# A five-layer transformer in split float32: gate and up products with 512 moving columns

### What is the reference?

```python
def swiglu(h, w_gu, w_down):                      # layers 1 to 4, FF = 2816
    g, u = jnp.split(h @ w_gu, 2, axis=-1)
    return (jax.nn.silu(g) * u) @ w_down

# layer 5
u = depthwise_conv_centred(hn @ w_up[layer], conv_w[layer], conv_b[layer])   # 3 taps
val, gate = jnp.split(u, 2, axis=-1)
h = h + gate2 * ((jax.nn.silu(gate) * val) @ w_down[layer])
```

### Which lines change?

The high and low activations of one chunk now lie side by side in one tile `hboth`. In gate and up, the high half of a weight tile is loaded once and multiplied with both, 512 columns, into one whole bank (first half: high part, second half: low part); the low half of the weights follows with 256 columns into the first half. A unit takes two banks where it took one. ScalarE copies the second half to SBUF and VectorE adds the first, and the gate and the convolution read that sum. The last down block moves from bank 2 to bank 7. The places of the new operations, and of the convolution's, in the fixed orders of ScalarE and VectorE are in the diff. The down product and the other projections stay as they were.

```diff
@@ -147,8 +147,8 @@
         acc = sb("acc", [P, 2, 512])
         X = sb("X", [P, C, S])
         XN = sb("XN", [P, C, S])
-        hhi = sb("hhi", [P, C, S], F32R)
-        hlo = sb("hlo", [P, C, S], F32R)
+        hboth = sb("hboth", [P, C, 2, S], F32R)
+        hhi, hlo = hboth[:, :, 0, :], hboth[:, :, 1, :]
         QT = sb("QT", [P, 8, S])
         KT = sb("KT", [P, 8, S])
         SCR = sb("SCR", [P, 6, 512])
...
@@ -267,7 +269,19 @@
         def down_bank(c):
-            return bank[4 + c // 2][:, S * (c % 2):S * (c % 2) + S] if c < C - 1 else bank[2][:, 0:S]
+            return bank[4 + c // 2][:, S * (c % 2):S * (c % 2) + S]
+        def ffn_bank(b, t):
+            return bank[2 * b + t]
+        def ffn_part(b, part):
+            return PS[:, 2 * b:2 * b + 2, S * part:S * part + S]
+        def ffn_sum(b):
+            return SCR[:, 4 + b, :]
         def out_bank(i, t):
...
@@ -1256,29 +1270,37 @@
                 f = plan.uffn[l]
+                def conv_centre(h, s_, add=0):
+                    act.wait_ge((g_sum, u_sum)[h], STEPS * l + s_ + 1 + 2 * add)
+                    if not (isinstance(add, int) and s_ == 0):
+                        act.wait_ge(a32_done, STEPS * l + s_ + 2 * add)
+                    for t in range(2):
+                        w = PAR_AT["conv"] + 16 * s_ + 8 * h + 4 * t
+                        dst = SCR[:, h, 256 * t:256 * t + 256]
+                        e = act.activation(dst, ffn_sum(h)[:, 256 * t:256 * t + 256], ACT.Identity,
+                                           scale=PAR[:, bass.ds(w + 1 + 32 * add, 1)], bias=PAR[:, bass.ds(w + 3 + 32 * add, 1)])
+                    e.then_inc(cv_act, 1)
                 def ffn_gate(s_, add=0):
                     first = isinstance(add, int)
                     if kind == "b2":
-                        for h in range(2):
-                            act.wait_ge(pe_unit, (f if s_ == 0 else f + 2 + 3 * (s_ - 1)) + h + 1 + 6 * add)
-                            if not (first and s_ == 0):
-                                act.wait_ge(a32_done, STEPS * l + s_ + 2 * add)
-                            for t in range(2):
-                                w = PAR_AT["conv"] + 16 * s_ + 8 * h + 4 * t
-                                dst = SCR[:, h, 256 * t:256 * t + 256]
-                                e = act.activation(dst, bank[h][:, 256 * t:256 * t + 256], ACT.Identity,
-                                                   scale=PAR[:, bass.ds(w + 1 + 32 * add, 1)], bias=PAR[:, bass.ds(w + 3 + 32 * add, 1)])
-                            e.then_inc(cv_act, 1)
                         act.wait_ge(cv_vec, 8 * s_ + 4 + 16 * add)
                         src = SCR[:, 0, :]
                     else:
-                        act.wait_ge(pe_unit, (f if s_ == 0 else f + 2 + 3 * (s_ - 1)) + 1 + 6 * add)
+                        act.wait_ge(g_sum, STEPS * l + s_ + 1 + 2 * add)
                         if not (first and s_ == 0):
                             act.wait_ge(a32_done, STEPS * l + s_ + 2 * add)
-                        src = bank[0][:]
+                        src = ffn_sum(0)
                     act.activation(SCR[:, 2, :], src, ACT.Silu).then_inc(sg_done, 1)
+                def part_copy(b, s_, add=0):
+                    act.wait_ge(pe_unit, (f if s_ == 0 else f + 2 + 3 * (s_ - 1)) + b + 1 + 6 * add)
+                    if not (isinstance(add, int) and s_ == 0):
+                        act.wait_ge(a32_done, STEPS * l + s_ + 2 * add)
+                    act.activation(two(ffn_sum(b)), ffn_part(b, 1), ACT.Copy).then_inc((g_part, u_part)[b], 1)
                 def ffn_hi(s_, add=0):
                     act.wait_ge(a32_done, STEPS * l + s_ + 1 + 2 * add)
...
@@ -1288,7 +1310,12 @@
                 if more_b2(l):
                     act.wait_ge(c_in_s, 32)
                     act.activation(CB[:], CB[:], ACT.Silu).then_inc(c_act, 1)
+                part_copy(0, 0)
+                part_copy(1, 0)
                 hi(f + 2)
+                if kind == "b2":
+                    conv_centre(0, 0)
+                    conv_centre(1, 0)
                 ffn_gate(0)
                 hi(f + 3)
                 ffn_hi(0)
...
@@ -1296,8 +1323,16 @@
                     for st in range(2):
                         hi(f + 4 + 3 * st, add=i)
                         hi(f + 5 + 3 * st, add=i)
-                        ffn_gate(1 + st, add=i)
+                        part_copy(0, 1 + st, add=i)
+                        if kind == "b2":
+                            conv_centre(0, 1 + st, add=i)
+                        else:
+                            ffn_gate(1 + st, add=i)
+                        part_copy(1, 1 + st, add=i)
                         hi(f + 6 + 3 * st, add=i)
+                        if kind == "b2":
+                            conv_centre(1, 1 + st, add=i)
+                            ffn_gate(1 + st, add=i)
                         ffn_hi(1 + st, add=i)
                 if l + 1 < L:
                     hi(plan.uin[l + 1] + 1)
...
@@ -1738,27 +1773,34 @@
                 more = l + 1 < L
                 a0 = LOOP_ADA[l]
+                def parts_add(b, s_, add=0):
+                    v.wait_ge((g_part, u_part)[b], STEPS * l + s_ + 1 + 2 * add)
+                    v.tensor_tensor(two(ffn_sum(b)), ffn_part(b, 0), two(ffn_sum(b)), ALU.add).then_inc((g_sum, u_sum)[b], 1)
+                def conv_sides(h, s_, add=0):
+                    v.wait_ge(cv_act, 2 * s_ + h + 1 + 4 * add)
+                    b = two(ffn_sum(h))
+                    d = two(SCR[:, h, :])
+                    base = 8 * s_ + 4 * h + 16 * add
+                    for tap in range(2):
+                        for t in range(2):
+                            w = PAR_AT["conv"] + 16 * s_ + 8 * h + 4 * t + (0 if tap == 0 else 2) + 32 * add
+                            src = b[:, t, 0:S - 1] if tap == 0 else b[:, t, 1:S]
+                            dst = d[:, t, 1:S] if tap == 0 else d[:, t, 0:S - 1]
+                            if tap:
+                                v.wait_ge(cv_vec, base + 1 + t)
+                            v.scalar_tensor_tensor(out=dst, in0=src, scalar=PAR[:, bass.ds(w, 1)], in1=dst, op0=ALU.mult, op1=ALU.add).then_inc(cv_vec, 1)
                 def ffn_act(s_, add=0):
                     if kind == "b2":
-                        for h in range(2):
-                            v.wait_ge(cv_act, 2 * s_ + h + 1 + 4 * add)
-                            b = two(bank[h][:])
-                            d = two(SCR[:, h, :])
-                            base = 8 * s_ + 4 * h + 16 * add
-                            for tap in range(2):
-                                for t in range(2):
-                                    w = PAR_AT["conv"] + 16 * s_ + 8 * h + 4 * t + (0 if tap == 0 else 2) + 32 * add
-                                    src = b[:, t, 0:S - 1] if tap == 0 else b[:, t, 1:S]
-                                    dst = d[:, t, 1:S] if tap == 0 else d[:, t, 0:S - 1]
-                                    if tap:
-                                        v.wait_ge(cv_vec, base + 1 + t)
-                                    v.scalar_tensor_tensor(out=dst, in0=src, scalar=PAR[:, bass.ds(w, 1)], in1=dst, op0=ALU.mult, op1=ALU.add).then_inc(cv_vec, 1)
                         v.wait_ge(cv_vec, 8 * s_ + 8 + 16 * add)
                         val = SCR[:, 1, :]
                     else:
-                        v.wait_ge(pe_unit, (f if s_ == 0 else f + 2 + 3 * (s_ - 1)) + 2 + 6 * add)
-                        val = bank[1][:]
+                        v.wait_ge(u_sum, STEPS * l + s_ + 1 + 2 * add)
+                        val = ffn_sum(1)
                     v.wait_ge(sg_done, STEPS * l + s_ + 1 + 2 * add)
                     if not (isinstance(add, int) and s_ == 0):
                         v.wait_ge(alo_done, STEPS * l + s_ + 2 * add)
...
@@ -1770,10 +1812,16 @@
                     v.tensor_tensor(alo[:, s_ % 2, :], SCR[:, 3, :], ahi[:, s_ % 2, :].bitcast(F32), ALU.subtract).then_inc(alo_done, 1)
                 lo(f + 2)
+                parts_add(0, 0)
                 if more_b2(l):
                     v.wait_ge(c_act, 2)
                 if more:
                     ada_sum(a0, 0, a0 % 2)
+                if kind == "b2":
+                    conv_sides(0, 0)
+                parts_add(1, 0)
+                if kind == "b2":
+                    conv_sides(1, 0)
                 ffn_act(0)
                 lo(f + 3)
                 act_lo(0)
...
@@ -1785,19 +1833,25 @@
                         if more:
                             ada_sum(a0 + 1 + st + 2 * i, 0, (a0 + 1 + st) % 2)
                         lo(f + 5 + 3 * st, add=i)
+                        parts_add(0, 1 + st, add=i)
                         if more:
                             ada_sum(a0 + 1 + st + 2 * i, 1, (a0 + 1 + st) % 2)
-                        ffn_act(1 + st, add=i)
+                        if kind == "b2":
```

(60 more changed lines are left out.)

### Where does the old version spend its time?

How to read it: one execution, slowest core, us unless ns; L and a number is a source line. 1 busy time by engine, 2 the same in 40 slices (tenths; PEclk the granted TensorE clock), 3 DMA queues, 4 the chain that set the end, 5 groups by cost and what they waited for, 6 DMA issues and landing times.

```text
span 1674.7 us, 30829 instructions
## 1 busy us (share of the span) xinstructions
PE 1591.7 (95%) x12553; PEld 1504.4 (90%) x12553; DVE 1213.3 (72%) x1629; ACT 791.8 (47%) x1042; POOL 87.0 (5%) x105
## 2 busy tenths in 40 slices
PE   2878999999999999999999999979999999999998
PEld 1857999999989999988899999769999989889998
DVE  6897877778368777864587777848777777676665
ACT  3444443356354334554454335545443467654543
POOL 0041000001000000011000000110000002300000
PEclk8989999999999999999999999999999999999999
DMA  9755787855246888563458884515978744345550
GB/s 391 304 218 178 307 317 292 314 191 199 89 201 263 333 305 311 213 227 105 151 226 333 320 305 171 214 76 198 367 293 321 265 155 160 113 163 187 189 175 26
DMA packets 54219, 383.75 MB, mean 229 GB/s; under 512 B 6256, under 2 KB 6512, under 8 KB 8448
## 3 DMA queue, kind: packets, MB, share of 16 engines
q1 hardware_dynamic: 50400, 363.75, 57.8%
q0 software_dynamic: 3744, 18.94, 3.1%
HBM read 378.47 MB, written 4.19 MB: 229 GB/s over the span
## 4 chain that ended last, share of the span: by engine, by line
PE 84%; DVE 9%; DMA 3%; ACT 2%; issue 1%; POOL 1%; SPq 0%; DVEq 0%; ACTq 0%
PE PS L1820 68%; PE PS L1841 4%; DVE wlo L1319 3%; PE PS L1962 2%; DMA CST<-cst_in 1%; DMA adar<-ada 1%; PE PS L1887 1%; PE PS L1988 1%; PE PS L1851 1%; ACT whi L922 1%; DVE adar L1337 1%; PE PS L2009 1%; DVE NM L1489 1%; DMA raw<-ada 1%; DVE SCR L1483 1%
## 5 line engine op out<-in xcount | busy, mean ns | idle before, releaser
L1820 PE MATMUL PS<-hhi,whi 128*128 128x256 f32 x2496 | 719.5, 288 | 5.2 <-DVE hlo L555 2.4
L1319 DVE TENSOR_TENSOR wlo<-raw,whi 128x2048 fp32r<-128x2048 f32 x234 | 537.0, 2295 | 245.9 <-ACT whi L922 245.6
L1820 PE MATMUL PS<-hlo,whi 128*128 128x256 f32 x2496 | 712.3, 285 | 0.0
L1820 PE MATMUL PS<-hhi,wlo 128*128 128x256 f32 x2496 | 711.6, 285 | 0.0
L922 ACT ACTIVATE whi<-raw 128x2048 fp32r<-128x2048 f32 x234 | 447.0, 1911 | 479.7 <-PE PS L1820 474.1
L1820 PEld LDWEIGHTS PS<-hhi,whi 128*128 128x128 f32 x2496 | 485.4, 194 | 15.8 <-issue 10.8
L1820 PEld LDWEIGHTS PS<-hlo,whi 128*128 128x128 f32 x2496 | 485.6, 195 | 1.3 <-issue 1.2
L1820 PEld LDWEIGHTS PS<-hhi,wlo 128*128 128x128 f32 x2496 | 485.3, 194 | 0.0
L1337 DVE CUSTOM_DVE_ANT_0 adar<-adar,CB 128x1024 f32<-128x1024 f32 x232 | 277.0, 1234 | 9.1 <-DMA adar<-ada 9.0
L1820 PE MATMUL PS<-ahi,whi 128*128 128x256 f32 x968 | 274.5, 284 | 1.1 <-DVE alo L1770 1.1
L1820 PE MATMUL PS<-alo,whi 128*128 128x256 f32 x968 | 273.9, 283 | 0.0
(11 more groups left out here) (228 smaller groups left out, 1416.4 us busy)
## 6 DMA issues: line engine op xcount, KB each, us to landing
raw<-weights SPq DMA_DIRECT2D x234, 1024.0 KB, 6.3
adar<-ada SPq DMA_DIRECT2D x104, 1024.0 KB, 5.7
adar<-ada POOLq DMA_DIRECT2D x12, 1024.0 KB, 6.6
raw<-ada SPq DMA_DIRECT2D x4, 1024.0 KB, 15.2
bias_rows<-acc POOLq DMA_DIRECT2D x12, 256.0 KB, 3.4
adar<-bias_rows POOLq DMA_DIRECT2D x8, 256.0 KB, 3.1
CST<-cst_in SPq DMA_DIRECT2D x1, 1128.0 KB, 22.7
CB<-c_in SPq DMA_DIRECT2D x2, 512.0 KB, 4.5
```

What stands on the lines that cost most here:

```text
L1319: v.tensor_tensor(wlo[:, u % CV, :], raw[:, u % RAW, :], whi[:, u % CV, :].bitcast(F32), ALU.subtract).then_inc(lo_done, 1)
L1820: m = pe.matmul(o, w(a), h(b), start=first and k_ == 0, stop=last and k_ == 2, skip_group_check=True)
```

### How fast was the old version?

| | before |
|---|---|
| median of 3 runs | 1675.81 us (1675.65 to 1680.83) |
| profiled execution: time, span | 1676.81 us, 1674.7 us |
| PE matmul busy | 1591.7 us (95%), 12553 matmuls |
| PE weight load busy | 1504.4 us (90%), 12553 loads |
| VectorE busy | 1213.3 us (72%) |
| ScalarE busy | 791.8 us (47%) |
| mean granted TensorE clock | 0.982 |

### Did it help?

The kernel now needs 1.9% more time.

| | before | after |
|---|---|---|
| median of four runs | 1676.2 us (1675.65 to 1680.83) | 1710.77 us (1702.07 to 1712.72) |
| profiled span | 1674.7 us | 1709.4 us |
| matmuls | 12553 | 10808 |
| PE weight load busy | 1504.4 us | 1425.9 us |
| VectorE busy, ScalarE busy | 1213.3, 791.8 us | 1280.8, 857.8 us |

The ratio to before is 1.0189, with a 95% interval from 1.0163 to 1.0216: the kernel became slower, by some 32 us by this ratio. The medians differ by 34.6 us and the two profiled spans by 34.7.

What follows compares the result with a forecast made beforehand. The prediction took TensorE to bound the feed-forward parts. From 1676 us it subtracted 38 for wide matmuls and added 30 for layer starts and the down product, giving 1668 us, range 1650 to 1688.

Steps and rivals of the forecast that it cites:

- the gain of the wide matmuls: Feed-forward trios: about 1740 of them change, 38 us gained, estimated, within 18 to 68 us.
- the starts and ends of the feed-forward parts: Each layer's feed-forward part: 28 us lost at five starts, 2 us for down-product chunk 6 released with chunk 7.
- TensorE is never idle within the steps: Feed-forward parts: TensorE bounds them and never idles, with matmul starts following each other at 0.120 us.
- A tile's three matmuls, 0.359 us, would take 0.337 us: Gate and up tiles: a trio of 0.359 us becomes about 0.337 us, with 0.320 and 0.349 as bounds.
- the surcharge: Each 256-column matmul: about 0.013 us beyond its columns, taken as a weight load that 256 columns don't cover.
- some surcharge stays: Neighbouring 512-column matmuls: 0.23 us apart where columns alone take 0.213, so part of the extra remains.
- TensorE (PE) idle for 4.2 us more at each layer's start: Pair's end to next gate: copy, split, subtraction and addition take 5.5 us, where zero matmuls filled 1.3 us.
- The half clock behind it costs 1.4 us: After each layer-start idle: clock at 0.50, as seen after 0.97 us idle, costs 1.4 us more.
- 28 us for five starts, 2 for the down product's last bank: Layer starts: 5.5 us each, 28 in all; down product: 2 us because chunk 6 is released with chunk 7.
- the waiting for the next up unit: Layer starts: a little waiting, given no size of its own, included in the 5.5 us per layer.
- Copies and additions cost nothing within the steps: Within the steps: VectorE and ScalarE keep slack, so their additions and copies cost nothing.
- Nothing outside the feed-forward parts: Rest of the kernel, mixers included: the forecast sum has no term for any change there.
- a slower case: Every matmul carries the surcharge: trios save 0.010 to 0.013 us, about 20 us, starts cost 30: 1686 us; no separate chance.

### Why was the prediction wrong?

The prediction was 1668 us, within 1650 to 1688, with faster as the likelier outcome; the time is 1710.77 us, outside that range. Two of its terms carry most of the miss: the gain of the wide matmuls was put at 38 us and measured 10.7, and the starts and ends of the feed-forward parts were put at 30 us and measured 40.0. The main cause of the measured outcome is the start of each layer's feed-forward part. There ScalarE splits the weights of the second step only behind two copies that wait for the first step's products. Moving that split back ahead of the copies, one line, brought the changed kernel to 1676.8 us, 1.0003 of the kernel before (0.9986 to 1.002). Delaying the same split in the kernel before, with nothing else changed, made that one 1705.1 us, 1.0165 of before. Each step of the prediction:

- **TensorE is never idle within the steps, so what a matmul costs there counts in full.** Right: a step (one gate, one up and one down unit) took 17.28 us before, and 17.28 again with only the narrow matmuls put back in the changed kernel, against 17.07 us with the wide ones.
- **A tile's three matmuls, 0.359 us, would take 0.337 us, since the surcharge was a weight load that 512 columns cover; 38 us gained.** Wrong, and the largest error. The three narrow matmuls took 0.360 us and the two that replace them 0.3534, so the gain was 0.0067 us where 0.022 was put down: 0.21 us a step, 10.7 us in 50 steps. With the narrow matmuls put back in the changed kernel its feed-forward parts grew by 10.9 us. The failed step is the reading of the surcharge. Measured by itself, a float32r matmul costs its columns and 0.013 to 0.014 us more at 256, 384 and 512 columns alike, so the wide one carries it as the narrow one does, and only one of three surcharges goes. The row that said so had been read: in the kernel before, two neighbours of 512 columns stood 0.23 us apart, which is 0.017 over their columns. It was weighed as "some surcharge stays" and not taken as the price, with which the two matmuls would have come to 0.23 + 0.12 = 0.35 us. By the distances measured one width at a time they would take 0.2275 + 0.121 = 0.3485 us. In the changed kernel, where the widths alternate, the next matmul starts 0.236 us behind a wide one and 0.117 behind a narrow one (means in the first layer's steps); why this pair takes 0.005 us more stays open.
- **TensorE (PE) idle for 4.2 us more at each layer's start.** Right, a little low: 4.52 us of waiting in the first layer, 22.6 us in five, by the chain of copy, split, subtraction and addition that was summed.
- **The half clock behind it costs 1.4 us.** Too small. That price came from one idle time of 0.97 us. Behind two others of like length in the same kernel, 0.95 us before 1124.36 us and 1.07 us before 1663.92 us, the clock stayed at 1.00, so one row was too little to price it from. Behind 4.5 us of idle the clock was at 0.50 in all five layers. In the first it stayed there until past 184 us, and the first gate and up products behind it took 13.9 us, where 11.3 is usual: 2.6 us; layers 1 to 4 lost 2.0 to 2.8 us in this way.
- **28 us for five starts, 2 for the down product's last bank.** Both too small: the starts came to 33.7 us and the ends to 6.3, 40.0 us in all, as the feed-forward parts grew by 29.3 us in spite of the 10.7 us gained in 50 steps. Layers 1 to 4 paid 6.5 to 7.3 us at their starts where 5.5 was put down, and the half clock is most of the difference. (4.2 and 1.4 us make 5.6 already, so the 5.5 held nothing for the waiting for the next up unit that was named with it.) Their ends cost 0.6 us each where 0.4 was put down. The convolution layer's start cost 5.7 us and its end 4.0; it grew by 7.6 us, and still by 4.4 us with the split moved back. In that kernel PE waits 3.2 us for the second step's up weights and 3.2 us for the last down product's low part; before, PE waited 0.97 us for the convolution at that start and 1.07 us at that end. Both waits stand behind VectorE's new order of additions, weight splits and the convolution's outer taps. The sum had not followed this layer's order to its end. That this order makes the waits is read from the timeline, and no run changed it alone.
- **Copies and additions cost nothing within the steps.** Right: with the copies and additions in place and narrow matmuls, a step took the 17.28 us that it took before the change, in all five layers.
- **Nothing outside the feed-forward parts.** The sum had no term for it. The profiled executions differ by 5.4 us there, 4.55 of it in the second layer's mixer. In two stretches of 12 us there the changed kernel's granted clock averaged 0.76 and 0.78 where PE was not idle. The kernel with the split moved back has the same mixer instructions, and its mixer took 139.1 us against 142.0 before and 146.6 in the changed kernel. PE was idle for 2.9 to 3.0 us of it in all three, and its mean granted clock was 0.988, 0.964 and 0.930. So this is the clock and not the instructions. It may not be chance: a second program, the same as the changed kernel up to there, took 146.6 us again, with the dips in the same places to within 0.5 us. What sets where the clock dips is open.

The sum of the two profiled executions, with the parts measured: 1674.7 - 10.7 + 40.0 + 5.4 = 1709.4 us. The prediction also named a slower case, in which every matmul carries the surcharge whatever its width, and gave it 1686 us. That was the true reading of the surcharge, though its saving of 0.010 to 0.013 us a tile was still above the 0.0067 measured. Its 1686 us failed by that, by the size of the starts and ends, the convolution layer's above all, and by the mixers.

The Trainium skill, in "TensorE: Matmul & The Clock Gate", section "Wait — 56ns, not 53.3ns?", puts the distance of matmuls at the columns over 2.4 GHz plus about 2.5 ns when the clock is full, and at exactly the columns over 1.2 GHz at half clock. The bf16 matmuls measured here by themselves, with 256 and 512 columns, agree (2.9 and 2.5 ns), and so does the half clock, where float32r matmuls of 256 columns stood 0.213 us apart in the kernel before. The float32r matmuls at full clock do not: 13 to 14 ns at 128 weight columns, and for float32r the measurement decides.

### What carries over to other kernels?

When an operation that waits for a product is put into an engine's fixed order, look first at what stood behind it in the old order and used to run during that product; here one misplaced split cost 34 us, over three times the 10.7 us that the idea gained in the steps. Price a wider matmul from rows of the same data type and the wider width, not from an explanation of the surcharge: what 512 columns could save here was one surcharge of 0.014 us in three, and half of that was measured. Price an idle stretch of TensorE together with the half clock behind it, from several stretches of like length and not from one: in these kernels the same idle time was followed by quite different stretches of half clock.

### What did the runs show of the hardware?

- At full clock, a float32r matmul with 128 weight columns costs 0.0133 to 0.0144 us beside its columns at 256, 384 and 512 columns (48 matmuls of one width in a row), and bf16 0.0025 to 0.0029. With 64 weight columns the surcharge at 256 columns falls to 0.007 us, at 512 it doesn't fall (0.017). With 128 columns float32r matmuls stood 0.111 us apart, where the columns are 0.053.
- Widths that alternate cost a little more than the same widths in rows: 512 and then 256 columns took 0.236 + 0.117 = 0.353 us in the changed kernel, against 0.2275 + 0.121 measured separately.
- At half clock 256-column float32r matmuls stood 0.213 us apart (nine distances from 1489.36 to 1491.28 us in the kernel before, granted clock 0.50), which is their columns at 1.2 GHz without a surcharge.
- The half clock behind an idle time varied, also behind idle times of one length. Behind about 1 us of idle in the kernel before there were 3.3 us of work at half clock in one place (0.97 us of idle) and none in two others (0.95 and 1.07 us); behind 3.1 us, in the kernel before with its split delayed, 3.4 to 5.8 us; behind 4.5 us, in the changed kernel, 3.7 to 6.1 us. With the split moved back no idle time stood at the starts of layers 1 to 4, and the clock stayed at 1.00 there in all four.
- Stretches of matmuls in the second layer's mixer, whose instructions no kernel changed, ran at dips of the granted clock that differ between kernels: the mixer took 139.1, 140.5, 142.0 and 146.6 us. Differences of 5 us between the profiled executions of two such kernels can come from there.
